# Silu from Exp, Ln and Exp of attention's table, one quad at a time, and the second panel's keys and values projected early

### What is the reference?

```python
h = rmsnorm(x, g_mix);  p = h @ w_in          # conv value/gate, SGU u/v, attention q/k/v
y = concat(_rms(conformer_conv), _rms(chunked_sgu), _rms(stick_breaking_attention)) * g_out
x = x + y @ w_out
h = rmsnorm(x, g_ffn)
up = causal_dwconv(h @ w_up, ffn_conv_w, ffn_conv_b)      # width 3
gate, val = split(up)
x = x + (silu(gate) * val) @ w_down                       # the change acts here
```

### What was edited?

Silu of the gate is no longer one function. For each quad alone ScalarE computes exp(-g), VectorE clamps it, ScalarE computes ln(1 + that) and exp(- that), which is the sigmoid, in a tile `sg` of its own that takes the place of the fourth G2 buffer. GpSimd multiplies gate by value in V2 as soon as both are there, and that by `sg` later. The four steps (`gc`, `sig`, `sgc`, `prod`) come one group apart. In the first attention (panel 0), which runs alone, the keys and values of panel 1 are projected between slots, and its norm is finished earlier; free banks are then limited to three. At the start TensorE waits for one constant instead of three, and the small per-channel vectors are loaded after the inputs. ScalarE's Silu of the convolution branch stays as it was.

```diff
@@ -57,6 +57,12 @@
 DN_POS = {mp: n + 1 for n, mp in enumerate(DN_ORDER)}
+INB_ORDER = [list(range(16)) for i in range(8)]
+INB_ORDER[1] = list(range(4, 16)) + list(range(4))
+INB_POS = [{g: n + 1 for n, g in enumerate(o)} for o in INB_ORDER]
 
...
@@ -153,11 +160,11 @@
             add("sgq", a, 1)
-            for k in range(2, 16):
+            for k in ks:
                 add("inb", a, k)
                 if o is None and k >= 3:
                     add("cv", a, k + 1)
-                if k == 7:
+                if k == (7 if a != 1 else 3):
                     add("sgm", a)
...
@@ -202,12 +212,14 @@
                 add(*head.pop(0))
-            if u % 8 == 0 and u >= 8:
-                add("gc", i, u // 4 - 2)
+            if u % 4 == 0 and u >= 4:
                 add("gc", i, u // 4 - 1)
-            if u % 8 == 1 and u >= 9:
-                add("silu", i, u // 4 - 2)
-                add("silu", i, u // 4 - 1)
+            if u % 4 == 1 and u >= 5:
+                add("sig", i, u // 4 - 1)
+            if u % 4 == 2 and u >= 6:
+                add("sgc", i, u // 4 - 1)
+            if u % 4 == 3 and u >= 7:
+                add("prod", i, u // 4 - 1)
             if x is not None and 12 <= u < 44 and u % 4 == 3:
...
@@ -218,9 +230,13 @@
             if n == 1:
-                add("silu", i, 10)
+                add("sig", i, 10)
                 if early:
                     add(*tail.pop(0))
+            if n == 2:
+                add("sgc", i, 10)
+            if n == 3:
+                add("prod", i, 10)
             if part == 3:
...
@@ -268,13 +284,17 @@
                 k += 1
-        if n < 8:
-            add("n1q", 1, n)
-        elif n == 8:
+        if n < 4:
+            add("n1q", 1, 2 * n)
+            add("n1q", 1, 2 * n + 1)
+        elif n == 4:
             add("n1m", 1)
             add("n1r", 1)
-        elif n < 17:
-            add("n1s", 1, n - 9)
+            for m in range(8):
+                add("n1s", 1, m)
+        elif n >= 6:
+            add("inb", 1, n - 2)
+            add("ev", 1, n - 2)
     for s in chain(0):
...
@@ -392,10 +412,12 @@
 _last = [None] * 8
+_open = False
 _free_run = {"ina", "inb", "out", "mx", "sgm", "n2m", "setup"}
 for _n, _s in enumerate(STEPS):
     if _s[0] == "sa":
         _i, _k = _s[1], _s[2]
+        _open = _k <= NSLOT[_i]
         if _k < NSLOT[_i]:
...
@@ -476,10 +498,11 @@
     V2 = []
-    for k in range(4):
+    for k in range(3):
         G2.append(alloc("G2%d" % k, [128, 2, 512], F32))
     for k in range(3):
         V2.append(alloc("V2%d" % k, [128, 2, 512], F32))
+    sg = alloc("sg", [128, 2, 512], F32)
     th = alloc("th", [128, 2, 512], F32, at=R)
...
@@ -527,10 +550,10 @@
                     e.dma_start(out=cb[:, :], in_=cb_d).then_inc(sm["cst"], 16)
-                    for l in range(L):
-                        e.dma_start(out=pvt[l][:, :], in_=pv_d[l]).then_inc(sm["pv"], 16)
-            e.dma_start(out=ch[:, :], in_=ch_d).then_inc(sm["cst"], 16)
-            e.dma_start(out=ones32[:, :], in_=cf_d[:, 0:128]).then_inc(sm["cst"], 16)
+            for l in range(L):
+                e.dma_start(out=pvt[l][:, :], in_=pv_d[l]).then_inc(sm["pv"], 16)
+            e.dma_start(out=ch[:, :], in_=ch_d).then_inc(sm["cs2"], 16)
+            e.dma_start(out=ones32[:, :], in_=cf_d[:, 0:128]).then_inc(sm["cs2"], 16)
             e.dma_start(out=trm[:, :], in_=cf_d[:, 128:256]).then_inc(sm["mk"], 16)
...
@@ -631,19 +654,25 @@
                     e.wait_ge(sm["c2"], n3 + 1)
-                    e.tensor_tensor(out=G2[qd % 4][:, :, 0:2], in0=G2[qd % 4][:, :, 0:2], in1=both[:, 0],
+                    e.tensor_tensor(out=G2[qd % 3][:, :, 0:2], in0=G2[qd % 3][:, :, 0:2], in1=both[:, 0],
                                     op=ALU.add).then_inc(sm["gc"], 1)
                     e.tensor_tensor(out=V2[qd % 3][:, :, 0:2], in0=V2[qd % 3][:, :, 0:2], in1=both[:, 1],
                                     op=ALU.add).then_inc(sm["vc"], 1)
-                elif k == "silu":
+                elif k == "sig":
                     qd = s[2]
-                    e.wait_ge(sm["sl"], 11 * i + qd + 1)
                     e.wait_ge(sm["t2"], 44 * i + 4 * qd + 4)
                     if i % 4 > 0:
+                        e.wait_ge(sm["gc"], 11 * (i - i // 4 - 1) + qd + 1)
                         e.wait_ge(sm["vc"], 11 * (i - i // 4 - 1) + qd + 1)
+                    e.tensor_tensor(out=V2[qd % 3][:, :, :], in0=G2[qd % 3][:, :, :], in1=V2[qd % 3][:, :, :],
+                                    op=ALU.mult).then_inc(sm["gp"], 1)
+                elif k == "prod":
+                    qd = s[2]
+                    e.wait_ge(sm["gp"], 11 * i + qd + 1)
+                    e.wait_ge(sm["rp"], 11 * i + qd + 1)
                     if qd == 0:
                         e.wait_ge(sm["dn"], 32 * i)
-                    e.tensor_tensor(out=actb[:, 2 * qd:2 * qd + 2, :], in0=G2[qd % 4][:, :, :], in1=V2[qd % 3][:, :, :],
+                    e.tensor_tensor(out=actb[:, 2 * qd:2 * qd + 2, :], in0=V2[qd % 3][:, :, :], in1=sg[:, :, :],
                                     op=ALU.mult).then_inc(sm["pr"], 1)
...
@@ -691,13 +720,14 @@
 
-            e.wait_ge(sm["cst"], 48)
+            e.wait_ge(sm["cst"], 16)
 
             for s in STEPS:
                 k, i = s[0], s[1]
                 if k == "setup":
                     b = BANK["setup", 0]
                     free(("setup", 0))
+                    e.wait_ge(sm["cs2"], 32)
                     for l in range(L):
...
@@ -1075,31 +1106,39 @@
                     if u % 2 == 0:
-                        dst = G2[qd % 4][:, pr, :]
-                        e.wait_ge(sm["pr"], max(11 * i + max(qd - 3, 0), 0))
+                        dst = G2[qd % 3][:, pr, :]
+                        e.wait_ge(sm["gp"], 11 * i + max(qd - 2, 0))
+                        e.wait_ge(sm["sl"], 11 * i + max(qd - 2, 0))
                         if u == 0:
                             e.wait_ge(sm["gl"], 2 * min(i + 2, 8))
                         elif u == 4:
                             e.wait_ge(sm["vn"], 4 * min(i + 2, 8))
                         elif u == 8:
                             e.wait_ge(sm["yb"], 2 * min(i + 2, 8))
-                        elif u == 12:
-                            e.wait_ge(sm["ys"], 2 * min(i + 2, 8))
                     else:
                         dst = V2[qd % 3][:, pr, :]
                         e.wait_ge(sm["pr"], max(11 * i + max(qd - 2, 0), 0))
-                        if u == 9:
-                            e.wait_ge(sm["mx"], 2 * min(i + 2, 8))
+                        if u == 1:
+                            e.wait_ge(sm["ys"], 2 * min(i + 2, 8))
                     e.activation(out=dst, in_=ps[:, b, :], func=AF.Identity, scale=pvc(i, PV_FW + 88 + u),
                                  bias=pvc(i, PV_FB + u)).then_inc(sm["t0"], 1)
-                elif k == "silu":
+                elif k == "sig":
                     qd = s[2]
-                    table(SILU)
+                    table(EXP)
                     e.wait_ge(sm["t2"], 44 * i + 4 * qd + 3)
                     if i % 4 > 0:
                         e.wait_ge(sm["gc"], 11 * (i - i // 4 - 1) + qd + 1)
-                    g2 = G2[qd % 4]
-                    e.activation(out=g2[:, :, :], in_=g2[:, :, :], func=AF.Silu).then_inc(sm["sl"], 1)
+                    e.wait_ge(sm["pr"], 11 * i + qd)
+                    if qd == 0:
+                        e.wait_ge(sm["mx"], 2 * min(i + 2, 8))
+                    e.activation(out=sg[:, :, :], in_=G2[qd % 3][:, :, :], func=AF.Exp, scale=-1.0).then_inc(sm["sl"], 1)
+                elif k == "prod":
+                    qd = s[2]
+                    table(EXP)
+                    e.wait_ge(sm["sk"], 11 * i + qd + 1)
+                    e.activation(out=sg[:, :, :], in_=sg[:, :, :], func=AF.Ln, bias=1.0).then_inc(sm["s3"], 1)
+                    e.wait_ge(sm["s3"], 11 * i + qd + 1)
+                    e.activation(out=sg[:, :, :], in_=sg[:, :, :], func=AF.Exp, scale=-1.0).then_inc(sm["rp"], 1)
                 elif k == "fr":
...
@@ -1271,13 +1310,17 @@
                     b = BANK["up", i, u]
-                    dst = (V2[u // 4 % 3] if u % 2 else G2[u // 4 % 4])[:, (u % 4) // 2, :]
+                    dst = (V2[u // 4 % 3] if u % 2 else G2[u // 4 % 3])[:, (u % 4) // 2, :]
                     e.wait_ge(sm["t0"], 44 * i + u + 1)
                     e.scalar_tensor_tensor(out=dst[:, 1:512], in0=ps[:, b, 0:511], scalar=pvc(i, PV_FW + 44 + u),
                                            in1=dst[:, 1:512], op0=ALU.mult, op1=ALU.add).then_inc(sm["t1"], 1)
                     e.wait_ge(sm["t1"], 44 * i + u + 1)
                     e.scalar_tensor_tensor(out=dst[:, 2:512], in0=ps[:, b, 0:510], scalar=pvc(i, PV_FW + u),
                                            in1=dst[:, 2:512], op0=ALU.mult, op1=ALU.add).then_inc(sm["t2"], 1)
+                elif k == "sgc":
```

(22 more changed lines are left out.)

### Where does the old version spend its time?

The page is one execution under the profiler, slowest core; times in us unless marked ns, Lnnn a source line. Parts: engine busy times, 40 slices in busy tenths (PEclk is TensorE's granted clock), DMA queues, the critical chain, the costliest instruction groups (busy, mean ns, idle before and its releaser), DMA issues.

```text
span 2376.8 us, 37695 instructions; the slowest of 8 cores (2356.4 to 2376.8 us)
## 1 busy us (share of the span) xinstructions
PE 2021.1 (85%) x9560; PEld 814.6 (34%) x9560; DVE 1573.8 (66%) x2422; ACT 1526.9 (64%) x2189; POOL 472.2 (20%) x497
## 2 busy tenths in 40 slices
PE   2769878988789988799888988899778998889898
PEld 1325332443224422234433533334222342223343
DVE  1757776588644878555886677758875487754583
ACT  1454775557776688894445467665768659889351
POOL 0010341012310023300241022211231101221032
PEclk9769998999899988899999999999998999889899
DMA  8628987744456434366676533344222351112443
GB/s 199 153 54 181 222 170 165 211 124 125 99 138 177 146 98 116 84 165 190 158 168 164 182 107 98 101 139 170 89 68 86 102 195 65 59 37 68 142 142 116
DMA packets 107052, 313.24 MB, mean 132 GB/s; under 512 B 12320, under 2 KB 13344, under 8 KB 106272
## 3 DMA queue, kind: packets, MB, share of 16 engines
q1 hardware_dynamic: 95904, 261.54, 34.2%
q0 software_dynamic: 10944, 49.29, 13.8%
HBM read 318.64 MB, written 66.06 MB: 162 GB/s over the span
## 4 chain that ended last, share of the span: by engine, by line
PE 50%; ACT 20%; DVE 13%; issue 13%; DMA 2%; POOL 1%; ACTq 1%; DVEq 0%; SPq 0%; POOLq 0%
PE ps L870 13%; PE ps L883 8%; PE ps L741 5%; PE ps L851 5%; ACT e L1001 4%; ACT sp L1016 4%; PE ps L730 4%; ACT L900 3%; PE ps L799 3%; ACT f L1007 3%; DVE acc L1234 3%; PE ps L790 2%; DVE e L1202 2%; PE ps L778 2%; DVE f L1211 2%
## 5 line engine op out<-in xcount | busy, mean ns | idle before, releaser
L870 PE MATMUL ps<-hT,W 128*128 128x512 bf16 x2816 | 680.1, 396 | 99.7 <-DVE G L1279 70.6
L870 PEld LDWEIGHTS ps<-hT,W 128*128 128x128 bf16 x2816 | 270.4, 101 | 467.1 <-issue 200.1
L1001 ACT ACTIVATE e<-ps 128x1024 bf16<-128x1024 f32 (+2 forms) x320 | 285.4, 892 | 160.6 <-PE ps L783 83.1
L1016 ACT ACTIVATE sp<-e 128x1024 f16<-128x1024 bf16 (+2 forms) x320 | 297.2, 929 | 141.8 <-DVE e L1202 132.2
L1202 DVE TENSOR_SCALAR e<-e 128x1024 bf16<-128x1024 bf16 (+2 forms) x320 | 171.4, 536 | 297.3 <-ACT e L1001 296.9
L1234 DVE SCALAR_TENSOR_TENSOR acc<-hc,pv,acc 128x512 f32<-128x512 f32 x480 | 365.2, 800 | 0.1
L883 PE MATMUL ps<-actb,W 128*128 128x512 bf16 x1408 | 354.7, 395 | 0.9 <-POOL actb L646 0.9
L1007 ACT ACTIVATE f<-ps 128x1024 bf16<-128x1024 f32 (+2 forms) x320 | 286.1, 894 | 30.6 <-PE ps L799 28.7
L1211 DVE TENSOR_TENSOR f<-e,f 128x1024 bf16<-128x1024 bf16 (+2 forms) x320 | 216.2, 676 | 107.7 <-ACT f L1007 105.1
L646 POOL TENSOR_TENSOR actb<-G,V 128x1024 bf16<-128x1024 f32 x88 | 208.0, 2381 | 328.2 <-ACT G L1102 325.9
L799 PE MATMUL ps<-sp,chs 128*128 128x512 f16 (+3 forms) x640 | 183.3, 370 | 86.6 <-ACT sp L1016 85.4
(11 more groups left out here) (108 smaller groups left out, 2082.1 us busy)
## 6 DMA issues: line engine op xcount, KB each, us to landing
W<-wb SPq DMA_DIRECT2D x252, 512.0 KB, 3.7
W<-wb SPq DMA_DIRECT2D x112, 352.0 KB, 3.1
xr<-xs SPq DMA_DIRECT2D x96, 256.0 KB, 3.6
W<-w POOLq DMA_DIRECT2D x36, 512.0 KB, 10.0
xr<-x SPq DMA_DIRECT2D x72, 256.0 KB, 4.5
wb<-W SPq DMA_DIRECT2D x36, 512.0 KB, 9.8
wb<-w POOLq DMA_DIRECT2D x36, 512.0 KB, 7.2
xs<-X SPq DMA_DIRECT2D x32, 256.0 KB, 5.0
```

The lines of the kernel that those rows point to most:

```text
L870: ins = e.matmul(ps[:, b, :], lhsT=wt[:, 256 * kk + c:256 * kk + c + 128], rhs=hT2[:, kk, :], start=kk == 0, stop=kk == 7)
L1001: e.activation(out=ee[g % 3][:, :, c0:512], in_=ps[:, 0:2, c0:512], func=AF.Exp).then_inc(sm["e1"], 1)
L1016: e.activation(out=sp[g % 2][:, :, c0:512], in_=ee[g % 3][:, :, c0:512], func=AF.Ln, bias=1.0).then_inc(sm["ln"], 1)
```

### What were the times without the change?

| | before |
|---|---|
| median of 3 runs (lowest, highest) | 2382.88 us (2380.68, 2418.18) |
| the profiled execution | 2378.37 us |
| its span, slowest core (of 2356.4 to 2376.8) | 2376.8 us |
| TensorE matmuls busy | 2021.1 us (85%) |
| VectorE busy | 1573.8 us (66%) |
| ScalarE busy | 1526.9 us (64%) |
| GpSimd busy | 472.2 us (20%) |
| one product of gate and value on GpSimd, mean of 88 | 2.381 us |
| the last square of an input tile ends, at the start | 33.4 us |
| mean granted TensorE clock of the core | 0.926 |

### Faster or slower?

The kernel now needs 4.7% more time.

| | before | after |
|---|---|---|
| median | 2381.78 us | 2522.41 us |
| the profiled execution's span | 2376.8 us | 2490.1 us |
| ratio, 95% interval | | 1.0467 (1.0446 to 1.0487) |

The ratio compares undisturbed executions of both; the disturbed ones stand above, so the two medians differ by more than it says. The kernel is slower by about 110 us, against a forecast of 8 us less.

A forecast was written before the change was run, and what follows sets the result against it. No engine was thought to have much room beside attention: of 50 us TensorE is busy 40.8, VectorE 39.6, ScalarE 43.0. Terms 40 - 36 - 9 - 3 gave 8 us less, 2375 us, range 2335 to 2420.

The forecast's parts named there:

- 23 us of ScalarE work "in the two where it has room": Up-projection windows: of 95 us net added ScalarE work, 23 us fall in the two windows where ScalarE has room.
- 5 us a window on the path, 40 us in all: Up-projection windows: of all added ScalarE, VectorE and GpSimd work, 5 us a window lengthens the path, 40 us in all.
- 36 us back for blocks of 4.6 us that go: ScalarE's two-load, two-Silu blocks vanish, five a window; TensorE waits 6 us less in each of six windows, 36 us.
- GpSimd's products "off the path", some 2 us a window: GpSimd's 88 added 2.4 us products stay off the path unless the last quad delays the down projection, some 2 us a window.
- The strongest way to the other side: All eight windows: doubled GpSimd work and clamps slow VectorE, with nothing gained back from the loads: 2425 us.
- The early keys and values, 9 us: 14 us of matmuls leave the stage after the first attention, which grows about 5 us: 9 us gained.
- the start, 3 us: TensorE no longer waits 33.9 us for a constant, but the inputs' squares end at 33.4 us: 3 us gained.

### Why was the prediction wrong?

I expected 8 us less and had it at 2375 us, with a range to 2420; the kernel takes 110 us more, ratio 1.0467. The step that failed is the price of the added work on the path: 5 us a window, 40 us in all, with "room" in the windows that have least attention. With the 36 us set against it the Silu part had 4 us in the sum; it cost the whole 110, and 83 of them go when ScalarE's two added passes go.

**The main cause.** Silu as exp(-g), a clamp, ln(1 + that) and exp(- that) makes a closed round over ScalarE, VectorE, ScalarE and GpSimd, whose queues work in order, for each of 88 quads (a quad is four groups of 128 channels of the up projection). ScalarE also evicts the up projection's PSUM banks, of which there are three; while it runs the two added passes of 1.06 us, or waits ahead of them, no further bank comes free and TensorE soon stops. In the last of the eight windows (a window is the gated MLP of one panel of tokens), which has no attention beside it, a quad's matmuls need 6.9 us, and its round takes 9.13. With the Silu part alone undone the kernel took 2381.6 us, ratio 0.9999: it is the whole loss. With only the logarithm and the second exponential left out it took 2409.4 us: 83 us of the loss are those two passes and the waits they bring.

TensorE's waits in the trace show it on two paths. Ahead of the up matmuls they rose from 99.7 to 167.9 us. Ahead of attention's matmuls that read ScalarE's `sp` they rose from 86.6 to 126.4 us: in windows with attention its own passes share ScalarE's queue with the added ones. With the Silu part undone the two waits are 105.1 and 89.2 us.

The 83 us can be split further, though only roughly. With the clamp put ahead of the convolution steps and GpSimd's first product behind it, ScalarE's wait for the clamp fell from 86 to 3 us and the kernel took 2457.6 us: some 34 us were that wait and the clamps' delay. From there to the kernel without the two passes it is another 48 us: the passes themselves, with about half of the wait for GpSimd behind them (50.4 us against 22.2). The two kernels also differ in the place of the clamp and of the first product, so 48 us is no clean price of the passes. With the passes and the last product moved one group earlier as well the kernel took 2466.2 us: with all the work standing, the least that any order of steps tried still lost was 75 us.

**23 us of ScalarE work "in the two where it has room".** The prediction charged 23 us of added ScalarE work to each of two windows and said that ScalarE has room there. These two windows, with least attention, lost 21.6 and 26.7 us, over two fifths of the loss. ScalarE was busy 48 of 133 us in the last window, but the average is over the up and the down projection: in the up part its four evictions and three passes are 6.3 us of every 6.9, so waits of 3.1 us a quad have no place to go. The busy share had to be worked out for the period that repeats, not for the window.

**"5 us a window on the path, 40 us in all".** Together with the 36 us set against it the term should have come to 4 us; the windows lost 2.6 to 26.7 us each, 115 us in all. I counted busy time only, and left out the two waits between engines that the new order of steps makes: 86 us for the clamp, which stood behind two convolution steps of 0.75 us, and 54 us for GpSimd, whose small correction stood behind a product of 2.35 us.

**36 us back for blocks of 4.6 us that go.** The loads went as counted, 68 of them, 87 us of ScalarE time. But two loads and two Silus in every second quad were replaced by a block of 2.1 us of passes, plus 1.1 and 3.1 us of another pass and waits, in every quad, and TensorE's wait ahead of the up matmuls did not fall by 36 us but rose by 68.

**GpSimd's products "off the path", some 2 us a window.** The tail was known but undersized: in the last window the down projection waits 7.5 us for the last quad's product. And the doubled work reaches VectorE: without the first product the kernel took 2461 us, 31 us less, and nearly all of that came from windows with attention. The strongest way to the other side had been named as this, doubled GpSimd work and clamps that slow VectorE, at 2425 us; it exists, but it is the smaller part, and the passes' round, which the prediction did not name, came on top.

**The early keys and values, 9 us, and the start, 3 us.** Of the 14 us of matmuls that left the stage behind the first attention 10.5 us came back (53.2 to 42.7 us), since the first up matmul now waits 3.1 us for its input. The first attention grew by 10.3 us instead of 5, although the granted clock between 100 and 150 us rose from 0.57 to 0.76; most of it is a stall of 8 us in which VectorE ran eight norm multiplications in a block, waiting for two input transfers, ahead of attention's clamp. Together with the start the first up matmul came 1.9 us earlier on the profiled cores, 4.5 us by the medians of the eight cores, instead of 12. With the Silu part undone nothing is left of it in the whole: there the start is 5 us shorter and the first window 7.5 us longer.

**What stays open.** How the last 26 us divide between the added clamps (64 us of VectorE time), the second product, and one fewer gate buffer was not measured. In the trace of the kernel without the two passes VectorE is busy 157 us more than before, and TensorE waits 26 us longer for VectorE's `f` of attention; that fits the 26 us, but no run separates them. The runs without the first product and without the two passes add up to 114 of 110 us, so the parts overlap a little. Two ways to open the round were not run: a second `sg` tile, so that the next exponential need not wait for the product, and GpSimd's small correction put ahead of that product.

### What carries over to other kernels?

Before a function is replaced by several passes to save table loads, write down the repeating period of the stage: the work of each engine in it, and the round of waits that the new chain closes. A chain that goes to another engine and back through in-order queues costs what stands ahead of it in those queues, and if the engine also frees PSUM banks, this stops TensorE once the slack of the period is used. Putting the clamp right where its input is ready gave back 30 of 110 us here. Whether it helps to keep the two long passes apart on the engine that evicts was not run.

### What did the runs show of the hardware?

A VectorE clamp that begins inside a GpSimd product ends only behind it: it took 0.68 us alone and 1.89 us when it started 1.0 us into a product of 2.36 us, ending 0.5 us behind it; with the product ordered behind the clamps their mean fell from 1122 to 689 ns. The Trainium skill, "SBUF — State Buffer", section "SBUF: two separate sides", says that some VectorE instructions and GpSimd take turns on one pair of ports, held for a whole instruction; these clamps agree.

It reaches work that stood there before, too: attention's clamps rose from 594 to 710 ns in the mean. In the trace of the kernel after, 147 of the 224 meet no GpSimd multiplication and take 425 ns, and 77 begin inside one and end 0.28 us behind it (median). Not every VectorE instruction is held: 247 of the convolution steps, which read PSUM, begin inside such a multiplication and take 0.75 us, as the others do.

A switch of tables took 1.28 us in this trace and no more. Before the change, after an eviction that ends at 575.09 us:

```profile
575.11 1.28 ACT L900 ACT_TABLE_LOAD   x1
...
576.40 2.00 ACT L1102 ACTIVATE G<-G 128x1024 f32<-128x1024 f32 x2
```

The Trainium skill, "ScalarE: Activation LUTs", section "What ACT_TABLE_LOAD costs", gives 1283 ns for the load and about 1380 ns more of drain, 2.66 us in all. The trace agrees on the load (1283 ns in the mean of 101) and shows no time for the rest: ScalarE stands idle 2.9 us in all ahead of the 101 loads.
